# Small products of ones at the start of TensorE's program, and the lanes' spread spaced over four steps

## The edit

TensorE waits for the first constant alone (the column of ones), runs five 128 x 128 x 128 products of ones into a bank that the projection overwrites later, and then waits for the other constants and turns x as before. After the first half of x is turned it runs four more such products, ahead of the wait for the first weights. Separately, the four products that spread the lanes, which stood together ahead of step 4 of the last part of the value projection, now stand one each ahead of steps 4, 5, 6 and 7.

```diff
@@ -514,6 +514,12 @@
+            def warm_up(n):
+                for _ in range(n):
+                    mm(pb[3][:, 0:P], ones[:, 0:1].to_broadcast([P, P]), ones[:, 0:1].to_broadcast([P, P]), start=True, stop=True)
+
+            pe.wait_ge(consts, 1)
+            warm_up(5)
             pe.wait_ge(consts, NCONST)
             def turn_x(j):
...
             turn_x(0)
+            warm_up(4)
             for k in range(KC):
...
-            def spread_lanes():
+            def spread_lane(hd):
                 pe.wait_ge(v_sb, 2)
-                for hd in range(M_HEADS):
-                    mm(pb[5 + hd // 2][:, (hd % 2) * SEQ:(hd % 2 + 1) * SEQ],
-                       ident[0:M_HEADS, hd:hd + 1].to_broadcast([M_HEADS, P]), lane[4], start=True, stop=True
-                       ).then_inc(m_bcast, 1)
+                mm(pb[5 + hd // 2][:, (hd % 2) * SEQ:(hd % 2 + 1) * SEQ],
+                   ident[0:M_HEADS, hd:hd + 1].to_broadcast([M_HEADS, P]), lane[4], start=True, stop=True
+                   ).then_inc(m_bcast, 1)
...
-            project(U_V, 1, 1, 4, v_done, {3: turn_lanes, 4: spread_lanes})
+            project(U_V, 1, 1, 4, v_done, {3: turn_lanes, 4: lambda: spread_lane(0), 5: lambda: spread_lane(1),
+                                          6: lambda: spread_lane(2), 7: lambda: spread_lane(3)})
```

## The program it belongs to

```python
proj = x @ w_in                                   # (256 x 1024) @ (1024 x 3080)
q, k, v, o, gates = jnp.split(proj, [...], axis=-1)
gates = GATE_SOFTCAP * jnp.tanh(gates / GATE_SOFTCAP)
logi = gates[..., :M_HEADS]
logf = jax.nn.log_sigmoid(gates[..., M_HEADS:])
...
b = jnp.cumsum(logf, axis=-1)
d = jnp.where(tri, b[..., :, None] - b[..., None, :] + logi[..., None, :], -jnp.inf)
m_t = jnp.maximum(m_inter, d.max(-1))
s = jnp.einsum('bhjd,bhsd->bhjs', q, k) * jnp.exp(d - m_t[..., None])
```

## Where the time went without the edit

| | |
|---|---|
| time, median of 3 | 661.67 us (659.28 to 661.89) |
| time of the profiled execution | 659.14 us |
| span of its profile | 657.4 us |
| PE busy | 636.0 us, 97% |
| DVE busy | 293.5 us, 45% |
| ACT busy | 151.1 us, 23% |
| PE in the chain that ended last | 94% |
| q and k projection (L537), in the page's groups | 29.7 us busy, 128 records |
| HBM read | 229.87 MB, 351 GB/s over the span |

### One profiled run, no edit

How to read it: one execution, slowest core, us unless ns; L and a number is a source line. 1 busy time by engine, 2 the same in 40 slices (tenths; PEclk the granted TensorE clock), 3 DMA queues, 4 the chain that set the end, 5 groups by cost and what they waited for, 6 DMA issues and landing times.

```text
span 657.4 us, 7148 instructions
## 1 busy us (share of the span) xinstructions
PE 636.0 (97%) x2734; PEld 284.1 (43%) x2734; DVE 293.5 (45%) x774; ACT 151.1 (23%) x339; POOL 18.1 (3%) x36
## 2 busy tenths in 40 slices
PE   6999999999999999999999999999999999999993
PEld 5854564564333333333324455555343333333331
DVE  0010303367435345254266356668534435436356
ACT  1030343232121121121223042334121021021122
POOL 2030200000000000000000000100000000000000
PEclk9999999999999999999999999999999999999998
DMA  8999936257999999999999991847999999999981
GB/s 302 387 404 347 424 132 218 102 211 261 407 424 422 421 421 421 420 422 420 421 417 412 420 405 42 370 150 268 403 420 421 422 421 420 422 421 422 420 354 65
DMA packets 41446, 231.42 MB, mean 352 GB/s; under 512 B 10169, under 2 KB 10169, under 8 KB 15810
## 3 DMA queue, kind: packets, MB, share of 16 engines
q1 hardware_dynamic: 36976, 230.72, 86.2%
q10 hardware_dynamic: 4434, 0.21, 0.5%
HBM read 229.87 MB, written 1.05 MB: 351 GB/s over the span
## 4 chain that ended last, share of the span: by engine, by line
PE 94%; DVE 4%; DMA 1%; ACT 1%; issue 0%; SPq 0%; DVEq 0%; ACTq 0%
PE pb L673 34%; PE pb L478 20%; PE pb L703 16%; PE pb L537 4%; PE pb L725 4%; PE pb L838 2%; PE pb L646 2%; PE pb L428 1%; PE pb L435 1%; PE pb L648 1%; PE pb L446 1%; DVE bufC L1475 1%; DMA ring<-in_w_in_a 1%; PE pb L884 1%; PE pb L595 1%; PE pb L488 1%
## 5 line engine op out<-in xcount | busy, mean ns | idle before, releaser
L478 PE MATMUL pb<-ring,hT 128*128 128x512 f32 x320 | 144.8, 598 | 0.1
L703 PE MATMUL pb<-ring,bufC 128*64 128x512 f32 x512 | 116.4, 596 | 0.9 <-DVE bufC L1475 0.9
L673 PE MATMUL pb<-ring,hT 128*64 128x512 f32 x512 | 113.5, 593 | 0.0
L673 PE MATMUL pb<-ring,bufB 128*64 128x512 f32 x480 | 106.4, 593 | 1.9 <-DVE bufC L1484 1.9
L1475 DVE STREAM_TRANSPOSE bufC<-bufC 32x128 f32<-32x128 f32 x256 | 103.0, 402 | 3.8
L1501 DVE COPY bufA<-pb 32x512 f32<-32x512 f32 x64 | 43.7, 682 | 118.1 <-PE pb L703 117.1
L478 PEld LDWEIGHTS pb<-ring,hT 128*128 128x128 f32 x320 | 58.3, 190 | 64.0 <-issue 62.0
L673 PEld LDWEIGHTS pb<-ring,hT 128*64 128x64 f32 x512 | 36.4, 137 | 71.5 <-issue 71.5
L703 PEld LDWEIGHTS pb<-ring,bufC 128*64 128x64 f32 x512 | 34.8, 137 | 68.1 <-issue 65.3
L673 PEld LDWEIGHTS pb<-ring,bufB 128*64 128x64 f32 x480 | 33.9, 137 | 69.3 <-issue 65.4
L1062 ACT ACTIVATE bufA<-pb 32x512 f32<-32x512 f32 x64 | 37.7, 589 | 111.1 <-PE pb L703 110.3
(11 more groups left out here) (244 smaller groups left out, 424.8 us busy)
## 6 DMA issues: line engine op xcount, KB each, us to landing
ring<-in_w_gu SPq DMA_DIRECT2D x124, 1024.0 KB, 21.2
ring<-in_w_down SPq DMA_DIRECT2D x64, 1024.0 KB, 21.0
ring<-in_w_in_a SPq DMA_DIRECT2D x11, 1024.0 KB, 18.9
ring<-in_w_out_a SPq DMA_DIRECT2D x4, 1024.0 KB, 21.0
ring<-in_w_q_b SPq DMA_DIRECT2D x4, 1024.0 KB, 23.0
ring<-in_w_out_b SPq DMA_DIRECT2D x4, 1024.0 KB, 23.4
bufA<-in_w_gu SPq DMA_DIRECT2D x2, 1024.0 KB, 6.3
hT<-in_w_gu SPq DMA_DIRECT2D x2, 1024.0 KB, 7.7
```

What stands on the lines that cost most here:

```text
L478: last = mm(pb[bank][:, :], hT[:, k, t * P:(t + 1) * P], slot(i0 + k // 2)[0][:, k % 2, c * HALF:(c + 1) * HALF], start=k == 0, stop=k == ...
L673: last = mm(pb[0][c * 64:(c + 1) * 64, :].rearrange("p (a n) -> p a n", a=2), xe[m % 2][:, k, g * SLOTS:(g + 1) * SLOTS], w.rearrange("p ( ...
L703: last = mm(to[c * 64:(c + 1) * 64, :], heT[u == EXPERTS - 1][:, (2 * hf + j) * 64:(2 * hf + j + 1) * 64], w[:, j, c * HALF:(c + 1) * HALF ...
```

## Timing with the edit

The kernel needs nearly the same time, 0.37% less.

| | before | after |
|---|---|---|
| time, median of 9 each | 661.67 us (659.28 to 662.65) | 658.67 us (658.4 to 659.25) |
| ratio after / before | | 0.9963 (95% interval 0.995 to 0.9977) |
| span of the profiled execution | 657.4 us | 656.9 us |
| PE busy | 636.0 us | 638.1 us |

The medians differ by 3.0 us, the two profiled spans by only 0.5 us. The profile before is of an execution of 659.14 us, so of the lower group. The nine after lie within 0.85 us. So there are two things to find: what the 0.5 us is made of, and what makes the upper group.

A forecast was written before the change was run, and what follows sets the result against it. TensorE, busy for 97% of the span, was taken to bound the kernel. 1.6 us saved at the start less 0.6 paid for the spacing gave 1.0 us gained; forecast 660.3 us, range 657.8 to 662.3.

The forecast's parts named there:

- the gain at the start: Start of the q and k projection: products of ones fill idle time, so it starts at full pace; 1.6 us saved.
- VectorE's slack: At the lanes' spread: VectorE gets the last lane some 2.5 us later, which was expected to be slack.
- the price of the spacing: At the lanes' spread: four entries into four-row products instead of one add about 0.6 us.
- half pace: Start of the kernel: TensorE runs at 1.2 instead of 2.4 GHz for some 3.8 us, read from the records' pace.
- an excess of 1.9 us: First 48 records of the q and k projection: 12.25 us taken, less 48 at 0.216 us.
- the two idle microseconds: Idle time between the turns, which end at 6.15 us, and the first weights at 8.16 us; half pace follows it.
- the fear that they would run past the weights: Rival at the start: four products outlast the weights' arrival, half pace stays, spreads drain the array; about 663 us, slower 0.04.
- its 0.2 us: At the lanes' spread: entering the four-row products costs about 0.2 us, from two projection records taking 1.05 instead of 0.86.

## Review

### Why the prediction was right, and which of its terms were not

The prediction of 660.3 us, with a range of 657.8 to 662.3 us and most of its chance within 0.5%, held the measured 658.67 us (ratio 0.9963, 0.995 to 0.9977). But its sum was a gain of 1.0 us (1.6 saved, 0.6 paid), its figure lay 1.4 us under the median before of 661.67 us without a term for the other 0.4 us, and 3.0 us came; between the two profiled executions it was 0.5 us. Of its steps, the gain at the start and VectorE's slack held, the price of the spacing was too small, and the largest effect of the spacing was missing. That the time still lay in the range is in part luck: the price was 0.56 us too small, a gain of 1.64 to 1.70 us in half of the executions was missing, and the two err to opposite sides.

**The main cause.** TensorE's clock stands at its lower level for less time, in two places. First, at the start: the first 48 records of the q and k projection take 10.63 us with the products of ones, against 12.25 to 13.32 us in the five profiles of the kernel before. Second, behind the spread of the lanes: in about half of the executions before (35 of 66) the time is near 661.8 instead of 659.3 us; these are the upper group. Both profiles of such executions show the granted clock falling as the four products over four rows end (0.60 and 0.58 over 68 to 72 us), with the next eight projection records in 5.33 and 5.27 us instead of 3.63. The nine executions after lie within 0.85 us, in one group, and the profiled one has a granted clock of 1.00 there. Against both gains stands the price of the spacing, 1.16 us. For one execution of the upper group (span 660.1 us) and the changed kernel's profiled one (656.9 us), whose first weights arrive at the same 8.14 us, the sum closes:

| us | before, upper group | after | won |
|---|---|---|---|
| first 48 records of q and k | 13.17 | 10.63 | 2.54 |
| turned lanes to the scores | 8.59 (73.35 - 64.76) | 8.11 | 0.48 = 1.64 fall, less 1.16 spacing |
| all the rest | 638.34 | 638.16 | 0.18 |
| span | 660.1 | 656.9 | 3.2 |

**The products at the start: held.** The prediction read half pace from the records' times, although the clock's column read 1.00, and expected 1.6 us from filling the idle time ahead of the weights. Profile against profile it is 1.62 us, and 2.54 us against the upper execution of the table, whose clock rose later. Of an excess of 1.9 us the prediction took 1.6 without a reason; the rest stays, since 10.63 us, in all five profiles with the products of ones, is 0.26 us above 48 records at 0.216 us. It placed the half pace behind the two idle microseconds between the turns and the weights. In fact the pace was low ahead of them already: four records of the turns took 1.10 and 1.13 us before, and 0.74 us once the products of ones had raised the clock. So the idle time cost no fall; the clock hadn't risen yet. The added products show the rise: ten records at 247 ns each ahead of x, eight at 132 ns each behind the turns. They end at 7.05 us, ahead of the weights at 8.14 us, so they delay nothing, and the fear that they would run past the weights did not come true. The Trainium skill, TensorE: Matmul & The Clock Gate, Part 1, says that the clock gate is released by activity of TensorE and that the monitor runs free of the kernel's start, so that the moment of the rise differs from run to run. The first part agrees with the 1.62 us won by nothing but added products. The second agrees with the spread of 12.25 to 13.32 us over five profiles of one kernel.

**The price of the spacing: too small.** The prediction put 0.6 us on three added visits to the products over four rows, 0.2 us for each, and only allowed that leaving might cost as much. Leaving does: a visit costs 0.19 us at the product (0.62 instead of 0.43) and 0.19 us at the pair behind it (1.05 instead of 0.86), together 0.39 us. The stretch from the turned lanes (the lanes turned into columns ahead of step 3, also by products over four rows) to the scores grew by three such visits, from 6.95 to 8.11 us, which is 1.16 us. The prediction had read its 0.2 us as the price of entering from the projection pair ahead of the spread (1.05 us instead of 0.86). That pair pays for leaving the turned lanes: it took 1.06 us also where a product over 128 rows came next. So the size it used was right for one half of a visit, read from a pair that shows the other half. It is the four rows that cost: with three products over 128 rows of the same width put in at such places, each took its bare 0.43 us, and the pair behind it 0.86. The rows of loads agree: the weights of a product over four rows are loaded only when the product before ends (0.76 us behind the end of the last load, against 0.24 us for a product over 128 rows). The Trainium skill, TensorEngine Tiling (Array Packing), section Key Properties, states: "Changing tiling mode (not just tile) drains the TensorE". The trace agrees in that the load no longer runs ahead at each change between forms 128*128 and 4*128; that it is this rule which acts is not shown by itself.

**VectorE's slack: held.** The prediction expected VectorE to get the last lane some 2.5 us later without holding anything up. It began on the spread lanes at 69.31 us instead of 67.20, and still made its products with the scores at 73.95 us instead of 74.42, in step with TensorE's lead. The chain stays on TensorE there.

**The fall behind the spread: missing.** Of the spacing the prediction saw the cost alone. With the products of ones left out and the spacing kept, the kernel took 660.9 us, in one group (660.14 to 661.58), although it pays the 1.16 us and starts as slowly as the upper group (13.00 us for the 48 records): the saved fall about pays for the visits (ratio to before 1.0008, 0.9993 to 1.0022). Its granted clock is 1.00 from 64 to 76 us, with the turned lanes at 64.76 us, the same moment as in one of the two profiles with the fall. The spacing is the known difference between the two, though it is one profile against one. The missing term could not be read from the one trace ahead of the change, since that was of an execution of 659.14 us, while two of the three times were 661.67 and 661.89 us. The gap of 2.5 us between the profiled execution and the median was the hint. The prediction instead took it as a scatter that it could leave in the range.

**Which half is worth it.** The products of ones alone took 657.34 us (ratio 0.9947, 0.9931 to 0.9963, 8 executions), a median 1.3 us under that of the whole change, about the price of the spacing. Seven of the eight lie within 0.8 us; the eighth, 658.63 us, is 1.3 us above the median and may have had a fall. The runs point to the moment at which the stretch begins, and not to a protection by the products of ones: with three more products of ones ahead of the value projection, which move the stretch by 0.65 us, four of ten executions were 1.1 to 1.8 us above the others. With the same delay and the spacing kept nine of ten lay within 1.1 us and one 1.0 us above the median. So the spacing buys steadiness at 1.16 us in each execution. Even without the products of ones it isn't shown to pay on average: a fall of 1.64 to 1.70 us in 35 of 66 executions is worth about 0.9 us (an estimate from these numbers), and the measured ratio of 1.0008 is within its interval of no change. Here the products of ones alone are the faster kernel.

**What stays open.** Why the products of ones alone left no second group in eight executions is argued from the moved stretch, and a rare fall isn't excluded. The fall in the moved kernel is inferred from times; the mean granted clock can't settle it, since executions without a fall there also have 0.994. Why the clock falls at one moment and not at another, and what in the products over four rows lets it, is not shown. Single executions above their group (658.63 us with the products of ones alone, 660.22 us with the spacing and the delay) have no profile. Whether the five products ahead of x or the four behind the turns matter more wasn't tried.

### What to carry to other kernels

Compare the profiled execution's own time with the median before building a sum on its rows: when they differ by more than the change is worth, the trace is of another group than the median, and a second profile of the unchanged kernel is worth more than a finer sum. Where TensorE bounds the kernel, look for longer durations in the records behind narrow products (here over four rows), and not only at the products. Filling dead time ahead of a late transfer with spare products cost nothing here, since they ended ahead of it. Weigh the price of a visit (0.39 us here, three added) against what a fall costs times the share of executions that have it (1.6 to 1.7 us in half of them here): here putting the narrow products together was the better choice by average time, and spreading them the steadier one.

### What the runs showed of the hardware that was not expected

- The granted clock fell in the middle of a stretch in which PE is busy to 100% by the profile: from 64.76 us, in the execution of 661.83 us, TensorE runs, in 3.3 us, 12 records over four rows and two over 128 rows, and then 5.27 us for eight records instead of 3.63. In profiles of the same kernel where this stretch began at 63.69 to 64.10 us, the clock stayed full.
- The clock's column can't be trusted at the very start: it reads 1.00 from 0 us on in every profile, while ten records of ones at 247 ns, and in the changed kernel's profile eight at 132 ns from 5.99 us on, show about half pace first. The fall at 68 us it did show.
- The same program with the same data had executions in two groups 2.5 us apart (medians 659.28 and 661.83 us), with nothing between 660.01 and 661.04 us in 66. In its five profiles the late rise at the start (13.17, 13.32 us for the 48 records) and the fall at 68 us came together. An estimate from the rows, with half of the time at the lower pace lost against 10.63 us, puts the rise at 11.3 to 12.0 us in the three without the fall and at 13.1 and 13.2 us in the two with it; the kernel with the spacing alone had it at 13.1 us too and no fall. So the upper group is about 0.9 us of later rise and 1.6 to 1.7 us of fall.
